# Late modulation pairs: scaled and added on ScalarE and VectorE, summed over partitions on TensorE

## The edit

ScalarE multiplies a pair's first row block by its column of silu(c), in place. VectorE multiplies the second by its own column and adds the first. TensorE multiplies the sum by 32 columns of ones. The pairs of g2 stand one unit later in the row of units than before; those of g3 stand where they stood, and the two rows of ga1 one unit later. Some semaphores are merged (`scale1_ready` and `scale2_ready` into `scales_ready`, `hf_exp` and `hf_ln` into `hf_steps`), with no other effect on the order of the work.

```diff
-        PAIR_AT = {"v1": ("g2", 0), "xb1": ("g2", 1), "cg1": ("g2", 2), "bg1": ("g2", 3)}
+        PAIR_AT = {"xb0": ("g2", 0), "cg0": ("g2", 1), "bg0": ("g2", 2), "gate00": ("g2", 3)}
         PAIR_AT.update({f"gate{n}1": ("g3", n) for n in range(4)})
-        ROW_AT = {"gate00": 4, "gate01": 5}
+        ROW_AT = {"gate01": 4, "gate10": 5}
+        PAIR_N = {"g2": 0, "g3": 4}
+        PAIR_SCALED_BEHIND = {"v0": ("g2", 0), "xb1": ("g2", 1), "cg1": ("g2", 2), "bg0": ("g2", 3)}
+        PAIR_SCALED_BEHIND.update({f"gate{n}0": ("g3", n) for n in range(4)})
...
-                arrived(pe, f"{group}_{n}")
-                w = pair_of(slot_of[f"{group}_{n}"])
-                for k in range(2):
-                    for i in range(4):
-                        last = mm(o[32 * i:32 * i + 32, :], lhsT=cpad[:, 2 * n + k, :], rhs=w[:, k, i * COL:(i + 1) * COL],
-                                  start=start and k == 0, stop=stop and k == 1)
...
+                pe.wait_ge(sem("pair_summed"), PAIR_N[group] + n + 1)
+                w = pair_of(slot_of[f"{group}_{n}"])
+                for i in range(4):
+                    last = mm(o[32 * i:32 * i + 32, :], lhsT=ones[:, 0:32], rhs=w[:, 0, i * COL:(i + 1) * COL], start=True,
+                              stop=True)
...
+            def pair_scaled(group, n):                       # ScalarE
+                slot = arrived(act_, f"{group}_{n}")
+                act_.wait_ge(sem("cpad_ready"), 1)
+                w = pair_of(slot)[:, 0, :]
+                af(w, w, ACT.Identity, scale=sc_c[:, 3, 2 * n:2 * n + 1]).then_inc(sem("pair_scaled"), 1)
...
+            def pair_summed(group, n):                       # VectorE
+                w = pair_of(slot_of[f"{group}_{n}"])
+                dve.wait_ge(sem("pair_scaled"), PAIR_N[group] + n + 1)
+                v.scalar_tensor_tensor(w[:, 0, :], w[:, 1, :], sc_c[:, 3, 2 * n + 1:2 * n + 2], w[:, 0, :], ALU.mult,
+                                       ALU.add).then_inc(sem("pair_summed"), 1)
...
             head_squares(krow)
+            pair_summed("g2", 0)
             rest_weights(M["cg"], (0,))
             head_factors()
             head_scaled(krow, 1, True, "k_normed")
             rest_weights(M["cg"], (1,))
-            modulation_sums("g2", 1)
+            pair_summed("g2", 1)
...
             for n in range(HEADS + 4):
-                if n in (2, 4):
+                if n in (1, 3, 5):
                     modulation_sums("g2", n // 2 + 1)
                 if n in (8, 10):
                     modulation_sums("g3", n // 2 - 3)
+                if n in (2, 4):
+                    pair_summed("g2", n // 2 + 1)
+                if n in (5, 7, 9):
+                    pair_summed("g3", n // 2 - 2)
...
                 if n >= 4:
                     values_rest("", n - 4, ya_l, ya_r)
                 if n < HEADS:
                     score_max("", n)
...
+            pair_summed("g3", 3)
             rest_weights(M["pa"])
             modulation_sums("g3", 3)
```

More of the change, by code:

```diff
@@ L949, in modulation_half @@
                 return last
-            def modulation_pair(group, n, o, start, stop):
-                arrived(pe, f"{group}_{n}")
-                w = pair_of(slot_of[f"{group}_{n}"])
-                for k in range(2):
-                    for i in range(4):
-                        last = mm(o[32 * i:32 * i + 32, :], lhsT=cpad[:, 2 * n + k, :], rhs=w[:, k, i * COL:(i + 1) * COL],
-                                  start=start and k == 0, stop=stop and k == 1)
-                return last
             def late_pair(group, n):
                 o = small.claim(pe, f"{group}_{n}")
-                modulation_pair(group, n, o, True, True).then_inc(small.done, 1)
+                pe.wait_ge(sem("pair_summed"), PAIR_N[group] + n + 1)
[3 more added lines that the diff above has]
+                              stop=True)
+                last.then_inc(small.done, 1)
             def modulation_row(c):
@@ L1177, in _ @@
             pe.wait_ge(sem("route_in"), 96)
-            pe.wait_ge(sem("scale2_ready"), 1)
+            pe.wait_ge(sem("scales_ready"), 3)
             for k in range(KD):
@@ L1688, in h1_leads @@
             def h1_leads(t, k0, n):
-                act_.wait_ge(sem("scale1_ready"), k0 // 4 + 1)
+                act_.wait_ge(sem("scales_ready"), k0 // 4 + 1)
                 for k in range(k0, k0 + n):
@@ L1743, in _ @@
                     modulation_sums(PAIR_AT[unit][0])
+                if unit in PAIR_SCALED_BEHIND:
+                    pair_scaled(*PAIR_SCALED_BEHIND[unit])
                 if unit == "gate00":
@@ L1854, in _ @@
                     act_.wait_ge(sem("hf_scaled"), u + 1)
-                    af(two_tiles(khT, u), two_tiles(khT, u), ACT.Exp, scale=-1.0).then_inc(sem("hf_exp"), 1)
+                    af(two_tiles(khT, u), two_tiles(khT, u), ACT.Exp, scale=-1.0).then_inc(sem("hf_steps"), 1)
                     if u == 1:
-                        act_.wait_ge(sem("hf_exp"), 2)
-                        af(khT, khT, ACT.Ln, bias=1.0).then_inc(sem("hf_ln"), 1)
+                        act_.wait_ge(sem("hf_steps"), 2)
+                        af(khT, khT, ACT.Ln, bias=1.0).then_inc(sem("hf_steps"), 1)
                         act_.wait_ge(sem("fox_exp_ln"), 1)
@@ L1861, in _ @@
                         lead_weights(M["fk"], (0,))
-                        act_.wait_ge(sem("hf_ln"), 1)
+                        act_.wait_ge(sem("hf_steps"), 3)
                         af(QE[0], khT, ACT.Exp, scale=-1.0).then_inc(sem("sigmoid_ready"), 1)
@@ L2160, in first_scales @@
                 v.scalar_tensor_tensor(scale1[:, 4 * h:4 * h + 4], mod[:, KD + 4 * h:KD + 4 * h + 4], 1.0, pc("g_norm1", 4 * h, 4),
-                                       ALU.add, ALU.mult).then_inc(sem("scale1_ready"), 1)
-                dve.wait_ge(sem("scale1_ready"), h + 1)
+                                       ALU.add, ALU.mult).then_inc(sem("scales_ready"), 1)
+                dve.wait_ge(sem("scales_ready"), h + 1)
                 dve.wait_ge(sem("xnT_ready"), 2 * h + 2)
@@ L2283, in _ @@
             v.scalar_tensor_tensor(scale2[:, :], mod[:, 4 * KD:5 * KD], 1.0, ffnmod[:, 2, :], ALU.add,
-                                   ALU.mult).then_inc(sem("scale2_ready"), 1)
-            dve.wait_ge(sem("scale2_ready"), 1)
+                                   ALU.mult).then_inc(sem("scales_ready"), 1)
+            dve.wait_ge(sem("scales_ready"), 3)
             dve.wait_ge(sem("route_in"), 96)
```

## The computation

```python
mod = jax.nn.silu(c) @ w_ada[l] + b_ada[l]              # one row c of 1024, w_ada 1024 x 6144
sh1, sc1, ga1, sh2, sc2, ga2 = jnp.split(mod, N_MOD, axis=-1)
h = modulate(rms_norm(x, g_norm1[l]), sh1, sc1)
z = h @ w_in[l]                                         # q, k, v, xb, bg, cg, gates
...                                                     # attention, gated convolution
merged = gate_a * (y_a @ w_pa[l]) + gate_b * (y_b @ w_pb[l])
x = x + ga1[:, None, :] * (merged @ w_o[l])
h2 = modulate(rms_norm(x, g_norm2[l]), sh2, sc2)
x = x + ga2[:, None, :] * hierarchical_moe(h2, ...)
```

## Where the time went without the edit

| | before |
|---|---|
| time, median of 3 | 1162.46 us |
| span of the profiled execution | 1159.7 us |
| TensorE busy | 1120.9 us (97%) |
| VectorE busy | 485.4 us (42%) |
| ScalarE busy | 415.9 us (36%) |
| GpSimd busy | 184.4 us (16%) |
| DMA, all engines | mean 286 GB/s |

### Profiler output for the unedited kernel

The page is one execution under the profiler, slowest core; times in us unless marked ns, Lnnn a source line. Parts: engine busy times, 40 slices in busy tenths (PEclk is TensorE's granted clock), DMA queues, the critical chain, the costliest instruction groups (busy, mean ns, idle before and its releaser), DMA issues.

```text
span 1159.7 us, 15465 instructions
## 1 busy us (share of the span) xinstructions
PE 1120.9 (97%) x5860; PEld 751.4 (65%) x5860; DVE 485.4 (42%) x968; ACT 415.9 (36%) x618; POOL 184.4 (16%) x79
## 2 busy tenths in 40 slices
PE   6899999999999999999989998999999999999998
PEld 3689777864444444444434444988878888888876
DVE  4686344662222222222212214689574653333136
ACT  4543643331111111211111115575465354344234
POOL 0303232000000000000000001200314064442522
PEclk9999999999999999999999998999999999999999
DMA  9968668789799999999999998443424366555451
GB/s 354 374 218 297 230 250 314 286 326 403 327 386 421 423 422 421 423 422 421 423 420 422 421 421 316 146 147 144 146 80 162 133 216 205 158 181 200 163 181 37
DMA packets 96393, 331.68 MB, mean 286 GB/s; under 512 B 8097, under 2 KB 30866, under 8 KB 70738
## 3 DMA queue, kind: packets, MB, share of 16 engines
q1 hardware_dynamic: 96064, 330.58, 73.6%
q0 software_dynamic: 80, 0.26, 0.1%
q10 hardware_dynamic: 194, 0.06, 0.0%
HBM read 329.84 MB, written 1.05 MB: 285 GB/s over the span
## 4 chain that ended last, share of the span: by engine, by line
PE 75%; DMA 17%; DVE 3%; ACT 2%; SPq 1%; issue 1%; DVEq 0%; ACTq 0%
DMA ring<-in_w 16%; PE ps L882 14%; PE ps L883 14%; PE ps L884 14%; PE ps L1256 13%; PE ps L1298 5%; PE ps L1228 1%; PE ps L1229 1%; DMA ring<-in_w_ada 1%; PE ps L957 1%; PE ps L1409 1%; DVE ring_r L2082 1%; ACT ring_r L1621 1%; SPq L752 1%; PE ps L1312 1%
## 5 line engine op out<-in xcount | busy, mean ns | idle before, releaser
L845 POOL TENSOR_TENSOR ring_r<-ring,ring_r 128x1024 fp32r<-128x1024 f32 x66 | 172.0, 2628 | 710.1 <-ACT ring_r L1621 710.0
L1256 PE MATMUL ps<-ring,arena 128*64 128x512 f32 x1008 | 225.9, 596 | 8.6 <-DMA ring<-in_w 7.5
L883 PE MATMUL ps<-ring_r,hl_r 128*128 128x512 f32 x528 | 209.7, 397 | 0.0
L882 PE MATMUL ps<-ring_r,hl_r 128*128 128x512 f32 x480 | 195.8, 408 | 6.6 <-DVE hr_r L2174 2.7
L884 PE MATMUL ps<-ring_r,hr_r 128*128 128x512 f32 x480 | 190.7, 397 | 0.0
L1621 ACT ACTIVATE ring_r<-ring 128x2048 fp32r<-128x2048 f32 x88 | 163.6, 1908 | 49.9 <-PE ps L884 44.9
L1256 PEld LDWEIGHTS ps<-ring,arena 128*64 128x64 f32 x1008 | 69.5, 137 | 148.8 <-issue 127.5
L2082 DVE TENSOR_TENSOR ring_r<-ring,ring_r 128x2048 fp32r<-128x2048 f32 x55 | 129.5, 2365 | 78.8 <-ACT ring_r L1621 78.5
L883 PEld LDWEIGHTS ps<-ring_r,hl_r 128*128 128x128 f32 x528 | 100.0, 189 | 21.8
L882 PEld LDWEIGHTS ps<-ring_r,hl_r 128*128 128x128 f32 x480 | 90.8, 189 | 33.5 <-issue 9.2
L884 PEld LDWEIGHTS ps<-ring_r,hr_r 128*128 128x128 f32 x480 | 90.8, 189 | 22.0
(11 more groups left out here) (371 smaller groups left out, 1618.6 us busy)
## 6 DMA issues: line engine op xcount, KB each, us to landing
ring<-in_w SPq DMA_DIRECT2D x91, 2048.0 KB, 21.5
ring<-in_w_in SPq DMA_DIRECT2D x20, 2048.0 KB, 10.8
ring<-in_w_ada SPq DMA_DIRECT2D x16, 1024.0 KB, 9.7
ring<-in_w_ffn_gate SPq DMA_DIRECT2D x11, 1024.0 KB, 5.4
ring<-in_w_ffn_up SPq DMA_DIRECT2D x11, 1024.0 KB, 8.0
ring<-in_w_ffn_down SPq DMA_DIRECT2D x5, 2048.0 KB, 7.9
ring<-in_w_ada SPq DMA_DIRECT2D x4, 2048.0 KB, 7.9
ring<-in_w_o SPq DMA_DIRECT2D x2, 2048.0 KB, 8.4
```

Of the source, the lines that this page charges most:

```text
L845: nc.gpsimd.tensor_tensor(rest[:, a:b], w[:, a:b], lead[:, a:b].bitcast(F32), ALU.subtract).then_inc(sem("w_rest_b"), 1)
L882: mm(o, lhsT=a_lead, rhs=b_lead, start=start, stop=False, skip_group_check=True)
L883: mm(o, lhsT=a_lead, rhs=b_rest, start=False, stop=False, skip_group_check=True)
L1256: last = mm(H[slots_of(e), :], lhsT=xs[:, k, slots_of(e)], rhs=w, start=k == 0, stop=k == KD - 1)
```

## On the chip

The kernel now needs 0.68% more time.

The changed kernel takes 1170.7 us (median of four runs, 1166.01 to 1171.84) against 1162.47 us before; the ratio is 1.0068, 95% interval 1.0048 to 1.0087. It is slower by 0.5 to 0.9%. Run again later beside other kernels it took 1171.2 us against 1161.9 us, ratio 1.0084 (1.0064 to 1.0103). The profiled execution took 1171.84 us, with a span of 1169.9 us.

A forecast was written before the change was run, and what follows sets the result against it. The prediction took TensorE, never idle from 69 to 184 us, as the bound. Its terms, -7.4 + 7 + 0.5 + 2 = about +2 us, shaded to +1.5, gave 1164.0 us, range 1158.5 to 1167.5.

The forecast's parts named there:

- eight pairs give back 7.4 us: Late pairs on TensorE: a pair costs 1.85 us, one row block instead of two takes half, so -7.4 us.
- g3_0's load would leave at 122.3 us: Load queue: g3_0 waits for g2_3's use and the small loads, leaves at about 122.3 us, is summed at 134.7.
- TensorE would wait 7 us for the bank: In gate01: TensorE wants the bank of head 2's values at about 128.0 us, gets it at 135.1; +7 us.
- small waits for the weights of bg, at g3_3 and ahead of pa: Smaller TensorE waits: 0.5 us for the weights of bg, about 2 us at g3_3 and pa.
- The first step that failed: At gate00: no wait was counted at its start; its weighted values were to end at about 120.1 us.
- its case of 1168 us: Strongest way to slower: late pairs block ScalarE and VectorE, holding up attention chain and gate0's weights; another 4 us, 1168 us.
- The second step that failed: TensorE's waits at gate01 (7 us), bg (0.5 us), g3_3 and pa (2 us) were counted without slower work behind them.
- +2: Whole kernel: the forecast's sum of -7.4, +7, +0.5 and +2 us, about +2 us before shading.
- The shading from +2 to +1.5: Whole kernel: the summed +2 us was lowered to +1.5 us, since later stages may have slack.
- Two small sums: Load, scaling and sum put at 12.5 us; g3_0's load leaving at about 122.3 us put as summed at 134.7.

## Looking back

### Why the kernel is slower, and where the prediction failed

The main cause: one late pair, the first of group g3, now holds TensorE for 6 us and then lets it work at half the clock. Its load waits until TensorE has used the pair before it, which now stands behind gate00 (load issued at 127.13 us). It lands 7.8 us later; ScalarE's scaling takes 2.0 and VectorE's sum 2.35 us. In VectorE's order of work the sum stands ahead of the read that frees the PSUM bank for head 2's values. TensorE stood idle for 5.95 us, to 139.8 us. With the later places and the full products TensorE came to this pair 9.25 us after the one before (124.56 to 133.81 us): the 7.8 us of the load fit into that, the 12.2 us of load, scaling and sum don't. With this pair alone multiplied in full by TensorE, without scaling and sum, and all else as changed, the kernel took 1163.0 us in place of 1171.2, with 1161.9 us before. Neither half of the change does it by itself: the later places with the full products took 1162.2 us, the added work with the pairs at their old places 1161.7 us, beside 1162.3 us before. Only the two together, the longer chain on the later release, miss TensorE's need.

The sum at the mark of 235 us, from the traces:

| | us |
|---|---|
| TensorE's own work on eight pairs: about 8.2 us in place of 14.8 | -6.6 |
| idle in gate01, for the bank of head 2's values | +5.95 |
| idle ahead of gate00 | +2.6 |
| other idle time at g2_1, g2_2, g3_3 and ahead of pa (0.24, 0.55, 0.43, 1.13) | +2.4 |
| low clock behind gate00's wait: 9 matmuls 0.43 apart, not 0.24 | +1.7 |
| low clock behind gate01's wait: 4.96 us for what took 2.23 | +2.7 |
| lateness already there before the first late pair | +0.5 |
| sum | +9.2 of 9.3 measured |

Point by point:

- That eight pairs give back 7.4 us, half of 1.85 each. Nearly right: a halved pair takes 0.99 to 1.07 us, so 6.6.
- That g3_0's load would leave at 122.3 us, held by the small loads, that its sum would be ready at 134.7, and that TensorE would wait 7 us for the bank. The mechanism was right and its size too (5.95 us), but every time was later: the load left at 127.13, since gate00 had started late. In the run with VectorE's sum put behind the reads, the load did leave right behind the small loads, at 123.35.
- That small waits for the weights of bg, at g3_3 and ahead of pa come to 2.5 us. The sum is near (2.4 us), partly by luck: TensorE did not wait for the weights of bg at all, but 0.8 us for the sums of g2_1 and g2_2, which no term held; at g3_3 and pa it was 1.6 us in place of 2.
- The first step that failed: gate00 was taken to start at about 112.6 us without a wait. The prediction named the weights of gate0 only in its case of 1168 us, with VectorE held up by the late pairs. TensorE was ready at 114.4 (1.8 us later than predicted, 1.3 of it the lateness and the waits at g2_1 and g2_2 above) and started at 117.03, behind VectorE's subtraction for gate0's weights. What held VectorE up at the end was GpSimd: two steps of the convolution just ahead of the subtraction took 2.5 us each in place of 0.49.
- The second step that failed: idle time was priced as idle time alone. The work behind it ran at the low clock and took 4.4 us more. These 4.4 us and the 2.6 us ahead of gate00 made +9 out of +2, and the time fell outside of the range of 1158.5 to 1167.5 us.
- The shading from +2 to +1.5 for slack in later stages had nothing to stand on: in the profiled run nothing of the delay at 235 us was made up.
- Two small sums were a little high: load, scaling and sum make 12.2 us, not 12.5, and from a load at 122.3 us they give 134.5, not 134.7. Neither changes the outcome.

The two convolution steps can be read in the traces. Lines of the convolution, before and after (durations in ns, min/median/max):

```profile
L2232 DVE SCALAR_TENSOR_TENSOR arena<-uy,pcol,arena x8: 483/485/486, 101.1 to 112.3; 128x256 f32<-128x256 f32 x8
```

```profile
L2248 DVE SCALAR_TENSOR_TENSOR arena<-uy,pcol,arena x8: 485/486/2506, 100.7 to 112.1; 128x256 f32<-128x256 f32 x8
```

and GpSimd at gate0's weights, before and after:

```profile
104.77 4.72 POOL L845 TENSOR_TENSOR ring_r<-ring,ring_r 128x1024 fp32r<-128x1024 f32 x2 [9.78 <-ACT ring_r L1621]
```

```profile
109.21 5.07 POOL L848 TENSOR_TENSOR ring_r<-ring,ring_r 128x1024 fp32r<-128x1024 f32 x2 [9.30 <-ACT ring_r L1620]
```

Before, GpSimd ran from 104.8 to 109.5 us, mostly while VectorE was idle. With the later load of gate0 it runs from 109.2 to 114.3, and the two slow steps fill nearly the same stretch (109.54 to 114.57), one for each of its two instructions. The Trainium skill, page "SBUF — State Buffer", section "SBUF: two separate sides", says that VectorE and GpSimd share a port pair as an exclusive lock, which the one that starts first holds for its whole instruction, and that a VectorE operation with two SBUF inputs needs it when GpSimd's instruction reads SBUF, as here. The trace agrees: a step of 0.49 us took about as long as one GpSimd instruction (2.5 us). With the subtraction moved ahead of the convolution, TensorE was not idle ahead of gate00, but the kernel still took 1168.3 us: the convolution held VectorE up all the same, the load of g3's first pair left only 1.5 us earlier, and TensorE stood idle for 6.06 us in gate01. With VectorE's sum of this pair moved instead behind three later steps of its own, the read of head 1's values first, it took 1164.0 us.

What stays open: how much of the spread of the changed kernel's runs (1166.0 to 1175.8 us) comes from where GpSimd meets the convolution. Of the 3.3 us between the spans of its two profiled runs none does, as they lie behind the mark at 235 us. No run took away both long waits at once, so whether halved pairs can make this kernel faster than before is not shown.

### What to carry to other kernels

Where a buffer has one slot, work added between its landing and its use must fit, together with the load, between two uses; count that chain for each use (here 12.2 us against 9.2), as the tightest one decides and not the mean. On an engine that works in order, put a wait that may be late behind the reads that free another engine's buffers. When you price a wait of TensorE, ask whether the work behind it will run at the low clock: here the two long waits, 8.6 us of idle time, brought 4.4 us more, while a wait of 2.36 us with the pairs at their old places brought none.

### What was not expected of the hardware

After only 2.6 us without work (114.4 to 117.0) TensorE's granted clock fell to its lower level (1.2 GHz; mean 0.56 of full from 118 to 121 us) and it was at full clock from about 120.6 us on; after 5.95 us without work it was back at about 144.7 us. The same followed two more waits ahead of gate00, of 2.64 us in the changed kernel run again and 2.71 us with g3's first pair multiplied in full. It does not follow each wait: with the added work at the old places TensorE had no work for 2.36 us ahead of gate00, and the granted clock stayed at its upper level (2.4 GHz; 1.00 from 120 to 122 us), as it did behind 1.74 us with gate0's subtraction moved ahead (1.00 from 124 to 128 us). At the lower level matmuls of 512 columns started 0.43 us apart, at the upper 0.23 to 0.24. The Trainium skill, page "TensorE: Matmul & The Clock Gate", section "Wait — 56ns, not 53.3ns?", gives 427 ns and 216 ns for these two; the trace agrees at the lower level and is about a tenth above it at the upper.
